# A hybrid decoder layer on 8 cores: dt, x0 and x1 computed by pairs of features, and four ada tiles moved into the mixers

### What is the reference?

```python
def _modulation(c, w, b):                      # w_ada: 1024 x 6144
    m = (jax.nn.silu(c) @ w + b)[:, None, :]
    return jnp.split(m, 6, axis=-1)            # sh1, sc1, ga1, sh2, sc2, ga2

def _layer(x, mods, ...):
    sh1, sc1, ga1, sh2, sc2, ga2 = mods
    h = _rmsnorm(x, g_mix) * (1 + sc1) + sh1
    proj = h @ w_in
    q, k, v, z, xbc, dt_raw = jnp.split(proj, SPLITS, axis=-1)
    o = attend(q, k, v)                        # prompt; sample: over 32 cached pages
    att = _diff_combine(o, ...)
    xbc_act, conv_state = _causal_conv(xbc, conv_prefix, conv_w, conv_b)
    ssd, h_T = _ssd_branch(xbc_act, z, dt_raw, ...)
    mix = jnp.concatenate([att, ssd], axis=-1) @ w_out
    x = x + ga1 * mix
    h2 = _rmsnorm(x, g_ffn) * (1 + sc2) + sh2
    u = jax.nn.relu(h2 @ w_up)
    x = x + ga2 * ((u * u) @ w_down)
    return x, k, v, conv_state, h_T
```

### Which lines change?

dt, x0 and x1 are computed together, two feature blocks at a time: tiles ada s and ada 4+s are taken as a pair, the modulation runs per pair (s = 0 to 3), and each pair's two features are multiplied into the three tiles at once, x1 in banks 5 and 7. The slot of x0 and x1 is loaded third, behind ada 0 and 4. x2 and x3 then come before q, and the gathers of the pages wait for q's second slot instead of the first high split. ada 20 to 23 and mod 10 and 11 go from MIDDLE to MIXERS, with bank 5 and bank 2 and a part buffer of their own; ada 16 to 19 go behind k0, k1 and k2. The scale's "+1" is folded into its bias once.

```diff
 MIDDLE = [
-    ("dt", 0), ("x", 0), ("ada", 8), ("ada", 9), ("x", 1), ("own", "q"), ("mod", 4), ("dt_sum", 0), ("ada", 10), ("turn_q", 0), ("dt_sum", 1),
-    ("x", 2), ("ada", 11), ("K", 0), ("dt_sum", 2), ("x", 3), ("mod", 5), ("turn_t", 0), ("ada", 12), ("K", 1), ("ada", 13), ("x", 4), ("mod", 6),
-    ("ada", 14), ("K", 2), ("x", 5), ("ada", 15), ("conv", 5), ("K", 3), ("own", "C"), ("mod", 7), ("ada", 16), ("K", 4), ("ada", 17),
-    ("own", "z"), ("turn_c", 0), ("mod", 8), ("ada", 18), ("k", 0), ("ada", 19), ("K", 5), ("k", 1), ("mod", 9), ("ada", 20),
-    ("ada", 21), ("K", 6), ("k", 2), ("mod", 10), ("ada", 22), ("ada", 23), ("K", 7), ("k", 3), ("mod", 11), ("new", 0),
+    ("x", 0), ("x", 1), ("dt", 0), ("ada", 8), ("x", 2), ("ada", 9), ("x", 3), ("own", "q"), ("mod", 4), ("ada", 10), ("turn_q", 0),
+    ("x", 4), ("ada", 11), ("K", 0), ("mod", 5), ("dt_sum", 0), ("x", 5), ("ada", 12), ("K", 1), ("conv", 5), ("dt_sum", 1), ("own", "C"), ("ada", 13),
+    ("dt_sum", 2), ("mod", 6), ("K", 2), ("turn_t", 0), ("turn_c", 0), ("ada", 14), ("own", "z"), ("ada", 15), ("K", 3), ("mod", 7), ("k", 0),
+    ("ada", 16), ("K", 4), ("k", 1), ("ada", 17), ("mod", 8), ("K", 5), ("k", 2), ("cfm", 0), ("ada", 18), ("K", 6), ("ada", 19), ("k", 3),
+    ("mod", 9), ("near", 0), ("K", 7), ("new", 0),
...
 MIXERS = [
-    ("tok", 0), ("tok", 1), ("att", 3), ("att_w", 2), ("pv", 4), ("tok", 2), ("tok", 3), ("turn_v", 3), ("tok", 4), ("att_w", 3), ("pv", 5), ("att_v", 0),
-    ("att_t", 2), ("z", 0), ("seg", 0), ("att_v", 1), ("att_t", 3), ("decay", 0), ("pv", 6), ("state", 0), ("turn_vs", 0), ("split", 0), ("split", 1),
-    ("low", 0), ("low", 1), ("gain", 0), ("att_v", 2), ("y", 0), ("pv", 7), ("att_v", 3), ("gate", 0), ("pv", 8), ("squares", 0), ("pv", 9), ("o", 0),
+    ("tok", 0), ("tok", 1), ("att", 3), ("att_w", 2), ("pv", 4), ("tok", 2), ("tok", 3), ("turn_v", 3), ("tok", 4), ("att_w", 3),
+    ("ada", 20), ("ada", 21), ("pv", 5), ("att_v", 0),
+    ("att_t", 2), ("z", 0), ("seg", 0), ("att_v", 1), ("att_t", 3), ("decay", 0), ("pv", 6), ("mod", 10), ("state", 0), ("turn_vs", 0), ("split", 0), ("split", 1),
+    ("low", 0), ("low", 1), ("gain", 0), ("ada", 22),
+    ("att_v", 2), ("ada", 23), ("y", 0), ("mod", 11), ("pv", 7), ("att_v", 3), ("gate", 0), ("pv", 8), ("squares", 0), ("pv", 9), ("o", 0),
...
-EARLY = (0, 1, 4, 5, 2, 3, 6, 7)
+EARLY = [("ada", 0), ("ada", 4), ("x", 0), ("ada", 1), ("ada", 5), ("ada", 2), ("ada", 6), ("ada", 3), ("ada", 7)]
...
-            pool.wait_ge(S("w_high"), 1)
+            arrived(pool, FIRST["own", "q"] + 1)
             for g in range(2 * GROUPS):
+                if g == 1:
+                    pool.wait_ge(S("pages_loaded0"), 16 * IP)
...
+            def first_tile(item, w, c0, m, s):
+                b0, b1, _ = banks_of(item)
+                for f in (2 * s, 2 * s + 1):
+                    pe.wait_ge(S("h_low"), f + 1)
+                    for k, (w_, x) in enumerate(three(w, (hh, hl))):
+                        st, en = f == 0 and k == 0, f == KT - 1 and k == 2
+                        mm(b0[0:m, 0:HF], w_[:, f, c0:c0 + m], x[:, f, 0:HF], start=st, stop=en)
+                        ins = mm(b1[0:m, 0:HF], w_[:, f, c0:c0 + m], x[:, f, HF:T], start=st, stop=en)
+                return ins
...
+            first_ada(0)
+            first_mod(0)
+            pe.wait_ge(S("table_ready"), 1)
+            pe.wait_ge(S("lam_exp"), 1)
+            for s in range(1, 4):
+                first_ada(s)
+                first_dt(s - 1)
+                first_mod(s)
+                first_x(0, s - 1)
+                first_x(1, s - 1)
+            first_x(0, 3).then_inc(S("even_ps"), 1)
+            first_x(1, 3).then_inc(used_sem[PLACE[FIRST["x", 1]]], 1)
+            first_dt(3).then_inc(S("dt_ps"), 1)
...
+                    if n == LATE_ADA:
+                        pe.wait_ge(S("att_sb"), H)
                     ada(n, True)
...
+                    if n == LATE_ADA // 2:
+                        pe.wait_ge(S("lg_ready"), 1)
```

More of the change, by code:

```diff
@@ L115 @@
 STREAM, FIRST, WIDE = [], {}, []
-for item_ in [("ada", j) for j in EARLY] + MIDDLE + TAIL:
+for item_ in EARLY + [i for i in MIDDLE if i not in EARLY] + MIXERS + TAIL:
     FIRST[item_] = len(STREAM) if slots_of(item_) else len(STREAM) - 1
@@ L127 @@
 LATE = WIDE.index(FIRST["out", 0])
-HIGH = [0, 1, 4] + [s % 2 for s in range(LATE - 3)] + [(1, 0, 2, 3, 5)[e % 5] for e in range(len(WIDE) - LATE)]
+HIGH = [0, 1, 0, 4] + [(s + 1) % 2 for s in range(LATE - 4)] + [(1, 0, 2, 3, 5)[e % 5] for e in range(len(WIDE) - LATE)]
 AHEAD = 3
@@ L134 @@
 SPARE = SLOTS + 3
-ORDER = [("ada", j) for j in EARLY] + MIDDLE + MIXERS + TAIL
+LATE_ADA = 20
+ORDER = EARLY + MIDDLE + MIXERS + TAIL
 def last_item(n):
@@ L149 @@
 TURNS = [i for i in MIDDLE + MIXERS if i[0].startswith("turn") or i[0] == "pv" and i[1] <= GROUPS]
-PROJ = [i for i in MIDDLE if i[0] in ("own", "x", "k", "v", "dt")]
+PROJ = [i for i in MIDDLE if i[0] in ("own", "x", "k", "v", "dt") and i != ("x", 1)]
 class Tally:
@@ L329, in split_low, with mod_bank, part_of @@
             nc.vector.tensor_tensor(slot_r(n), slot(n), high_of(s)[0], ALU.subtract).then_inc(S("w_low"), 1)
+        def mod_bank(n):
+            return bk[2 if n >= LATE_ADA // 2 else 6]
+        def part_of(n):
+            return at(5440, TP) if n >= LATE_ADA // 2 else part
         def next_slots(item):
             k = DENSE.index(item) + 1 if item else 0
+            if item == ("x", 0):
+                k += 1
+            if item == ("x", 1):
+                return []
             if item == ("out", 2):
@@ L360, in computed, with banks_of @@
                 used(eng, FIRST[item] + max(len(slots_of(item)) - 1, 0))
+        def banks_of(item):
+            if item == ("x", 1):
+                return bk[5], bk[7], S("x1_sb")
+            i = PROJ.index(item)
+            return bk[2 * (i % 2)], bk[2 * (i % 2) + 1], S(f"proj_sb{i % 2}")
         def projected(eng, item):
-            i = PROJ.index(item)
-            eng.wait_ge(S(f"proj_sb{i % 2}"), i // 2 + 1)
+            eng.wait_ge(banks_of(item)[2], 1 if item == ("x", 1) else PROJ.index(item) // 2 + 1)
         def turned(eng, item):
@@ L470, in ada @@
             def ada(j, biased):
-                n = FIRST["ada", j]
+                n, bank = FIRST["ada", j], bk[5 if j >= LATE_ADA else 4]
                 arrived(pe, n)
                 w = slot(n).rearrange("p (k c) -> p k c", k=KT)
-                cols = slice(j % 2 * IT, (j % 2 + 1) * IT)
+                side = j // 4 if j < 8 else j % 2
+                cols = slice(side * IT, (side + 1) * IT)
                 for f in range(KT):
                     r = 32 * (f % 4)
-                    ins = mm(bk[4][r:r + 2, cols], cT[:, 2 * f:2 * f + 2], w[:, f, :], start=(f < 4), stop=(f >= 4 + 2 * biased))
+                    ins = mm(bank[r:r + 2, cols], cT[:, 2 * f:2 * f + 2], w[:, f, :], start=(f < 4), stop=(f >= 4 + 2 * biased))
                 if biased:
@@ L483, in ada @@
                         half = slice(j % 2 * IT + q * P, j % 2 * IT + (q + 1) * P)
-                        ins = mm(bk[4][32 * q:32 * q + 2, half], cst[0:8, K_HOT8 + 2 * c:K_HOT8 + 2 * c + 2], bada[:, half],
+                        ins = mm(bank[32 * q:32 * q + 2, half], cst[0:8, K_HOT8 + 2 * c:K_HOT8 + 2 * c + 2], bada[:, half],
                                  start=False, stop=True)
@@ L504, in _ @@
             pe.wait_ge(S("bank4_zero"), 1)
[L505 to L514, removed]
             def pair(item):
                 n = PROJ.index(item)
-                if n >= 2:
-                    pe.wait_ge(S(f"proj_sb{n % 2}"), n // 2)
+                pe.wait_ge(S(f"proj_sb{n % 2}"), n // 2)
                 return bk[2 * (n % 2)], bk[2 * (n % 2) + 1]
@@ L529, in feat_tile @@
                 for f in range(KT):
-                    if item == MIDDLE[0]:
-                        pe.wait_ge(S("h_low"), f + 1)
                     for k, (w_, x) in enumerate(three(w, (hh, hl))):
@@ L536, in feat_tile, with first_ada, first_mod, first_dt @@
                 return ins
+            def first_tile(item, w, c0, m, s):
[7 more added lines that the diff above has]
+                return ins
+            def first_ada(s):
+                if s:
+                    pe.wait_ge(S("part_sb"), s)
+                ada(s, False)
+                ada(4 + s, False)
+            def first_mod(s):
+                pe.wait_ge(S("part_sb"), s + 1)
+                for t in range(4):
+                    ins = mm(bk[6][:, (4 * s + t) * 2:(4 * s + t + 1) * 2], part[:, t * P:(t + 1) * P],
+                             cst[:, K_KS2:K_KS2 + 2], start=True, stop=True)
+                ins.then_inc(S("mod_ps"), 1)
+            def first_dt(s):
+                pe.wait_ge(S("wdt_low"), 1)
+                w = [x[:, :].rearrange("p (k c) -> p k c", k=KT) for x in (wdt_h, wdt_l)]
+                return first_tile(("dt", 0), w, 0, SH, s)
+            def first_x(n, s):
```

(85 more changed lines are left out.)

### What does the profiler show before the change?

The page is one execution under the profiler, slowest core; times in us unless marked ns, Lnnn a source line. Parts: engine busy times, 40 slices in busy tenths (PEclk is TensorE's granted clock), DMA queues, the critical chain, the costliest instruction groups (busy, mean ns, idle before and its releaser), DMA issues.

```text
span 384.9 us, 7557 instructions; the slowest of 8 cores (375.0 to 384.9 us)
## 1 busy us (share of the span) xinstructions
PE 334.1 (87%) x2862; PEld 274.9 (71%) x2862; DVE 225.0 (58%) x340; ACT 176.5 (46%) x239; POOL 80.3 (21%) x86
## 2 busy tenths in 40 slices
PE   2865889999998979999999579948769999999992
PEld 0722568977764677768889457638659999999992
DVE  2136384878776443135321703666969888789862
ACT  1414254425358334135533315136075888696731
POOL 1000285004454505441035530200001000000000
PEclk9976579999999989999999955988959999999999
DMA  7999999996998998997245951650907999999900
GB/s 180 320 335 352 316 313 285 311 336 238 330 303 253 332 322 291 303 347 283 100 119 177 283 177 38 217 221 14 406 18 237 358 318 337 338 343 339 411 3 31
DMA packets 18582, 98.49 MB, mean 256 GB/s; under 512 B 3735, under 2 KB 3996, under 8 KB 9076
## 3 DMA queue, kind: packets, MB, share of 16 engines
q1 hardware_dynamic: 12708, 79.98, 61.9%
q0 software_dynamic: 5840, 18.04, 15.2%
HBM read 96.87 MB, written 1.14 MB: 255 GB/s over the span
## 4 chain that ended last, share of the span: by engine, by line
PE 61%; DVE 14%; DMA 11%; issue 6%; ACT 4%; SPq 1%; POOL 1%; DVEq 1%; ACTq 0%; POOLq 0%
PE bank L542 26%; PE bank L534 9%; DMA ring<-in_weights 9%; PE bank L535 8%; DVE ring_r L329 4%; PE bank L478 4%; DMA pages<-in_pages_v,idx 3%; ACT arena L826 2%; PE bank L563 2%; PE bank L652 2%; PE bank L512 1%; PE bank L741 1%; PE bank L695 1%; ACT high_r L320 1%; PE bank L704 1%
## 5 line engine op out<-in xcount | busy, mean ns | idle before, releaser
L534 PE MATMUL bank<-arena_r,high_r 128*128 128x260 f32 x224 | 60.7, 292 | 5.1 <-DVE ring_r L329 5.1
L542 PE MATMUL bank<-ring_r,arena_r 128*72 128x256 f32 (+1 forms) x216 | 62.1, 287 | 0.0
L446 POOL DMA_INDIRECT pages<-in_pages_k,idx x32 | 38.7, 1211 | 99.8 <-PE bank L652 57.7
L535 PE MATMUL bank<-arena_r,high_r 128*128 128x260 f32 x224 | 59.2, 286 | 0.0
L542 PE MATMUL bank<-high_r,arena_r 128*72 128x256 f32 (+1 forms) x304 | 56.5, 287 | 2.7 <-DVE arena_r L1136 2.6
L534 PEld LDWEIGHTS bank<-arena_r,high_r 128*128 128x128 f32 x224 | 43.0, 192 | 10.8 <-issue 10.8
L826 ACT ACTIVATE arena<-bank 128x260 f32<-128x260 f32 (+8 forms) x54 | 23.8, 474 | 56.1 <-PE bank L535 24.9
L329 DVE TENSOR_TENSOR ring_r<-ring,high_r 128x2048 fp32r<-128x2048 f32 x17 | 38.8, 2291 | 16.8 <-ACT high_r L320 16.8
L826 ACT ACTIVATE arena<-arena 128x523 f32<-128x523 f32 (+6 forms) x44 | 25.2, 585 | 43.6 <-DVE arena L1391 19.9
L446 POOL DMA_INDIRECT pages<-in_pages_v,idx x32 | 32.0, 1001 | 57.6 <-PE bank L563 41.4
L542 PEld LDWEIGHTS bank<-high_r,arena_r 128*72 128x72 f32 (+1 forms) x304 | 40.4, 147 | 4.1 <-issue 4.1
(11 more groups left out here) (258 smaller groups left out, 588.6 us busy)
## 6 DMA issues: line engine op xcount, KB each, us to landing
ring<-in_weights SPq DMA_DIRECT2D x56, 1024.0 KB, 11.5
arena<-in_weights SPq DMA_DIRECT2D x12, 1024.0 KB, 10.0
vtk<-in_weights SPq DMA_DIRECT2D x4, 1024.0 KB, 16.3
arena<-in_x_feat SPq DMA_DIRECT2D x2, 1040.0 KB, 9.0
arena<-in_gains SPq DMA_DIRECT2D x2, 288.0 KB
pages<-in_pages_k,idx POOLq DMA_INDIRECT x32, 9.7
pages<-in_pages_v,idx POOLq DMA_INDIRECT x32, 5.9
near<-bias_table POOLq DMA_DIRECT2D x2, 192.0 KB, 9.6
```

Source lines behind the costliest of these rows:

```text
L446: pool.indirect_dma_start(pages[:, g % 2, q * TP:(q + 1) * TP], None, src, bass.IndirectOffsetOnAxis(idx[:, page:page + 1], 0))\
L534: mm(b0[0:m, 0:HF], w_[:, f, c0:c0 + m], x[:, f, 0:HF], start=st, stop=en)
L535: ins = mm(b1[0:m, 0:HF], w_[:, f, c0:c0 + m], x[:, f, HF:T], start=st, stop=en)
L542: ins = mm(out, x_[:, f, m0:m0 + m], w_[:, j, :], start=start and j == 0 and k == 0, stop=stop and j == len(fs) - 1 and k == 2)
```

### How fast was the old version?

| | before |
|---|---|
| median of 3 runs | 385.64 us |
| profiled execution | 386.43 us |
| its span, slowest core (7) | 384.9 us (the others 375.0 to 381.1) |
| mean granted clock, core 7 | 0.918 |
| TensorE busy (PE) | 334.1 us, 87% |
| VectorE busy (DVE) | 225.0 us, 58% |
| ScalarE busy (ACT) | 176.5 us, 46% |
| GpSimd busy (POOL) | 80.3 us, 21% |
| HBM read | 96.87 MB, 255 GB/s over the span |
| chain that ended last | PE 61%, DVE 14%, DMA 11%, issue 6%, ACT 4% |

### What was expected?

The prediction took a chain of ada tiles to bound the start up to 56 us, then TensorE to about 200 us. Front, middle and mixers summed as 385.6 - 8 - 8 + 5 = 374.6 us, range 366 to 384 us.

### Did it help?

The edit cost 5.6% of the run time.

The changed kernel takes 407.27 us (median of 4 runs, 406.82 to 408.24) against 386.08 us for the kernel before beside it: a ratio of 1.056 with a 95% interval of 1.051 to 1.060, so 21.2 us slower. I had forecast 374.6 us.

The account below looks back on a forecast made before the run.

Parts of the forecast that it names:

- The front: Start of the kernel: dt, x0 and x1, fed by feature pairs at 8 us each, end near 60 us; gain 8 us.
- The middle: Stretch after the front: four ada tiles leave, about 5 us, and the DMA stall falls by 3 us; gain 8 us.
- The mixers: After the middle: ada 20, 21 and mod 10 lie on the chain at half clock; cost 5 us.
- The other side: Front at half clock, VectorE's x0 to x5 convolutions hold banks, mixers lose 10 us: about 390 us; slower given 0.11.

### Why was the prediction wrong?

The kernel became 21.2 us slower (ratio 1.056, 1.051 to 1.060) where 374.6 us and a gain of 11 us were forecast. The main cause is the order of the items in the two lists, which is also the order of VectorE's and ScalarE's work. Each `mod` is a product that spreads the result of two ada tiles, and it needs a copy of that result by VectorE: in the kernel before these products waited 0.8 us for their copies, in the changed kernel 32.2 us, with one wait of 14.4 us in the middle on every core and one of 10.9 to 12.9 us in the mixers. With the new front kept, but the middle in its old order and `gain` put behind `norm` in the mixers, the kernel took 376.04 us against 386.26 us for the kernel before beside it (ratio 0.975, 0.972 to 0.978). Between a kernel with only `gain` moved and that one nothing but the middle's order differs, with the buffers that follow from it, and the first product of value pages came 20.0 us earlier.

Below, points of the traces are medians over the 8 cores: the first product of value pages, which ends the middle, and the last transposes ahead of the up products, called the tail, which end the mixers. The changed kernel was 13.2 us later than the kernel before at the first and 25.4 us at the second.

- **The front, forecast 8 us.** The mechanism was right at its own place: dt, x0 and x1 ended at 57.7 us on TensorE, against 68.2 us that I had worked out for the kernel before. As a term of the sum it was mis-sized. With the new front alone and the old lists, the values came 1.7 us earlier and the tail 0.4 us, which is less than the cores of one execution differ among themselves. TensorE then idled for 2.7 to 5.8 us ahead of q, whose slot had landed only at 57.2 us (core 3), after a link of 10.89 us of waiting for weights. I had read "TensorE is nearly always busy" as "TensorE sets the pace", while the DMA share of the kernel before was 0.82 to 1.03 in the stretches from 50 to 140 us. That the transfers took the gain is read from the trace and not tested.
- **The middle, forecast 8 us of gain.** This is the step that failed. I counted what left the middle, four ada tiles and 4 MB, and took the rewritten order as free. In the old order the removal was worth 4.7 us at the values, and the four tiles with two `mod` had cost TensorE about 7 us. In the new order the values came 13.2 us later than before: the copy of ada 13's part stood behind a convolution's output, the scans of dt_sum 1 and z's two low splits, and TensorE idled 14.4 us at mod 6. Moving those items apart gave 5.9 us at the values, because a wait of 8.4 us came up at turn_t; with `gain`, turn_t, mod 5 and mod 7 moved as well it was 13.0 us. Against the old order 6.6 us are then left, which no run takes apart.
- **The mixers, forecast 5 us of cost.** I priced the four tiles on TensorE, at half clock, and put the waits of their `mod` products at nothing. The tiles cost nothing that can be seen: with `gain` moved away the stretch from the values to the tail took 84.6 us, against 86.4 us before. They came where TensorE had idled for value pages, for 4.9 us on core 7, and the clock of 0.57 at 220-240 us that I priced them at was that core's: six of the eight cores ran at 0.91 to 1.00 there. The cost came from a circle of three queues: `gain` on VectorE waited for the rows of gains, their load stood in the weight queue behind the place of ada 23, and mod 11 waited for the copy behind `gain`. It held TensorE for 12.9 us, and moving `gain` alone gave 13.6 us back at the tail.
- **The other side, told at 390 us.** It named VectorE with x0 to x5 back to back, which was near the truth, but through the banks of the projections and a clock at half in the front. In the changed kernel the front ran at full clock from 40 us on, the long waits were for the copies of the ada parts, and the time was 17 us worse.
- **The range.** 366 to 384 us with 0.80 for faster had room for sizes that are off, none for a new wait. The change permutes some fifty items that three engines each work through in order, and any of them could make one.

### What carries over to other kernels?

When one list orders every engine, moving an item moves it in all their queues. For each product that waits for a small copy, ask what now stands ahead of that copy on the engine that makes it, and what that one waits for in turn; this goes one step further than the rows of the old trace. A load that is issued by a queue that waits for a place is itself an item of such a list: whoever needs it early must not stand ahead of what frees the place.

When two orders are compared by a point in their traces, check that the same work lies ahead of it in both. By the last product of key pages the changed kernel was 18.2 us later than the kernel before, but 6.0 us of that was one tile, k3, which the new order has ahead of that product and the old one behind it.

Where an engine and the transfers are both near full in a stretch, time won before it may not be kept: here 10 us won at the front's end were 1.7 us at the values.

### What did the runs show of the hardware?

A wait costs more than its length. After the 14.4 us of idle time at mod 6 (core 6 of the changed kernel) TensorE's granted clock was 0.50 at 120-140 us, the lower level of 1.2 GHz, and the products behind ran at half speed: the mod product took 1.95 us for two where it takes 1.05 us at full clock, and ada 14's sixteen took 1.89 us against 1.04 us. The clock was 0.62 at 140-141 us and full at 141-142 us, 13 us after the wait had ended, with short bursts and a further wait of 2.0 us in between. The Trainium skill, TensorE: Matmul & The Clock Gate, section What's actually happening, has the engine's clock gated down to 1.2 GHz when it has been idle; the trace agrees, by the stretch above.

The same effect parts the cores of one execution. In the kernel before, core 7 waited 4.9 us for value pages, ran their product of 32 in 1.94 us and was at a clock of 0.57 at 220-240 us; core 3 waited 2.6 us, ran it in 1.08 us and was at 1.00. They ended at 384.9 and 377.0 us, though core 7 had come to its first value pages 0.7 us earlier. Which core is the slowest changes from run to run of the same kernel; that the clock decides it each time is not shown.
